# Two whole gate tiles instead of one at each change of head pair in TensorE's order

## The edit

A stretch of `tiles` gate tiles has 16 * tiles matmuls. The weight of its second unit is set so that this unit gets 32 of them in place of 16; the others share what is left. In a stretch of 5 tiles and 20 units (the first unit has none) each of the other 18 units goes from 64/18 to 48/18 gate matmuls, in one of 6 tiles from 80/18 to 64/18. The first stretch, that of the first head pair, and the final tile are as they were. The second tile of the two comes before the same PV as the first.

```diff
@@ chunk_counts
         u0, c0 = len(out), out[-1] if out else 0
         w = [0.0 if h and i == 0 else 1.0 + (0.7 if u0 + i in scored else 0.0) for i in range(n)]
         if h:
-            w[1] = sum(w[2:]) * 16.0 / (16 * tiles - 16)
+            w[1] = sum(w[2:]) * 32.0 / (16 * tiles - 32)
         out += [c0 + int(round(16 * tiles * sum(w[:i + 1]) / sum(w))) for i in range(n)]
     return out
```

## The program it belongs to

```python
def layer(x, pos, ...):
    z = rms_norm(x, norm_g) @ w_in                       # 2048 -> 7168
    q, k, v, ga, u, vc, gb = split(z)
    oa = dilated_attention(rope(q), rope(k), v)          # 16 heads x 64, windows (128,1) (512,4) (2048,16)
    oc = gelu(u) * spatial_mix(layer_norm(gelu(vc)))     # 8 groups x 128 channels
    a = oa * silu(ga)                                    # the gate of the attention half
    c = oc * silu(gb)                                    # the gate of the other half
    return x + concatenate([a, c]) @ w_out
```

## Baseline

| | before |
|---|---|
| time, median of 2 runs (us) | 988.37 (979.82 and 996.92) |
| the profiled execution (us) | 978.83 |
| span of the profiled core (us) | 977.3 |
| spans of the 8 cores (us) | 958.6 to 977.3 |
| TensorE busy (us, share) | 886.8, 91% |
| VectorE busy (us, share) | 577.3, 59% |
| ScalarE busy (us, share) | 372.2, 38% |
| GpSimd busy (us, share) | 141.0, 14% |
| TensorE's share of the chain that ended last | 61% |
| granted TensorE clock, mean of the core | 0.971 |

### Profiler output for the unedited kernel

One profiled execution on the slowest core, in us unless ns is written; L12 is line 12 of the kernel. 1 busy time (PEld: TensorE's weight loads), 2 busy tenths in 40 slices (PEclk: granted clock), 3 DMA queues, 4 the chain that ended last, 5 costly groups with the idle time before them and its releaser, 6 DMA issues.

```text
span 977.3 us, 17316 instructions; the slowest of 8 cores (958.6 to 977.3 us)
## 1 busy us (share of the span) xinstructions
PE 886.8 (91%) x5828; PEld 501.3 (51%) x5878; DVE 577.3 (59%) x1049; ACT 372.2 (38%) x574; POOL 141.0 (14%) x184
## 2 busy tenths in 40 slices
PE   3789998999998999699799979988978999899997
PEld 1334443444554564244466756656756666544442
DVE  1385457768679762067746646776757777523344
ACT  4471264522121103254411210366657777511112
POOL 4000000000000000032310211133423433100000
PEclk9999998999998999799799999999979999999999
DMA  9999561514162359920399797886997959324422
GB/s 199 205 253 195 163 207 41 152 47 143 33 196 95 110 123 195 196 48 1 44 186 171 135 156 113 186 147 150 167 183 147 209 104 221 135 87 172 172 110 74
DMA packets 99525, 138.55 MB, mean 142 GB/s; under 512 B 38544, under 2 KB 82704, under 8 KB 95072
## 3 DMA queue, kind: packets, MB, share of 16 engines
q0 software_dynamic: 45056, 55.53, 37.9%
q1 hardware_dynamic: 51584, 77.51, 25.7%
q10 hardware_dynamic: 2800, 4.40, 1.3%
HBM read 166.40 MB, written 26.54 MB: 197 GB/s over the span
## 4 chain that ended last, share of the span: by engine, by line
PE 61%; DMA 14%; DVE 10%; ACT 7%; issue 7%; POOL 1%; DVEq 0%; ACTq 0%; POOLq 0%; SPq 0%
PE ps L888 21%; PE ps L1031 13%; PE ps L890 11%; DMA arena<-w_in 10%; PE ps L985 6%; PE ps L972 3%; PE ps L953 3%; DMA arena<-cvt 2%; ACT arena L1054 2%; DVE arena L1395 2%; ACT arena L1151 1%; DVE arena L1402 1%; PE ps L825 1%; DVE arena L1356 1%; ACT L1157 1%
## 5 line engine op out<-in xcount | busy, mean ns | idle before, releaser
L888 PE MATMUL ps<-arena 128*128 128x352 bf16 (+2 forms) x1607 | 285.5, 336 | 0.5
L890 PE MATMUL ps<-arena 128*128 128x512 bf16 (+1 forms) x934 | 214.2, 384 | 10.3 <-DMA arena<-w_in 8.4
L888 PEld LDWEIGHTS ps<-arena 128*128 128x128 bf16 x1616 | 160.3, 100 | 116.9 <-issue 4.5
L890 PEld LDWEIGHTS ps<-arena 128*128 128x128 bf16 (+1 forms) x960 | 93.7, 99 | 122.4 <-issue 15.8
L985 PE MATMUL ps<-arena 128*128 128x352 bf16 (+1 forms) x704 | 131.9, 315 | 4.8 <-DMA arena<-w_in 3.5
L1031 PE MATMUL ps<-arena 128*128 128x512 bf16 (+1 forms) x565 | 123.8, 379 | 2.5 <-DVE arena L1465 1.9
L1151 ACT ACTIVATE arena<-ps 128x512 bf16<-128x512 f32 x160 | 95.2, 597 | 65.7 <-PE ps L953 64.5
L1031 PEld LDWEIGHTS ps<-arena 128*128 128x128 bf16 (+1 forms) x576 | 55.8, 97 | 70.4 <-issue 2.5
L985 PEld LDWEIGHTS ps<-arena 128*128 128x128 bf16 x704 | 67.5, 99 | 38.0 <-issue 7.7
L1469 DVE TENSOR_TENSOR arena<-arena 128x512 bf16<-128x512 bf16 x120 | 53.7, 452 | 51.3 <-ACT arena L1151 49.9
L972 PE MATMUL ps<-arena 128*128 128x128 bf16 (+2 forms) x736 | 63.0, 215 | 16.1 <-DVE arena L1465 12.9
(11 more groups left out here) (136 smaller groups left out, 882.1 us busy)
## 6 DMA issues: line engine op xcount, KB each, us to landing
arena<-xt_halo SPq DMA_DIRECT2D x16, 1024.0 KB, 9.9
arena<-w_in POOLq DMA_DIRECT2D x8, 2048.0 KB, 30.1
vscr<-arena SPq DMA_DIRECT2D x48, 192.0 KB, 5.4
arena<-ckt POOLq DMA_DIRECT2D x16, 512.0 KB, 8.9
arena<-cvt POOLq DMA_DIRECT2D x16, 512.0 KB, 9.8
arena<-w_in POOLq DMA_DIRECT2D x8, 1024.0 KB, 16.2
arena<-x_own SPq DMA_DIRECT2D x8, 1024.0 KB, 5.4
y_own<-arena SPq DMA_DIRECT2D x8, 1024.0 KB, 4.5
```

The lines of the kernel that those rows point to most:

```text
L888: ins = E.matmul(out=nbank(k)[:, 0:nt], lhsT=W[:, j, b * 128:(b + 1) * 128], rhs=xnT[:, j, t0:t0 + nt], start=(j == 0), stop=(j == 15))
L890: ins = E.matmul(out=nbank(k)[0:nt, :], lhsT=xnT[:, j, t0:t0 + nt], rhs=W[:, j, :], start=(j == 0), stop=(j == 15))
```

## Measured

Slower: a run takes 0.91% more time than it did.

The kernel with two whole tiles at the pair change is slower by 0.9%: the ratio of its times to those of the kernel before is 1.0091, with a 95% interval of 1.0062 to 1.0119. In microseconds that is about 987 against 979. The medians of all runs lie closer, 987.84 (13 runs) and 986.39 (12 runs), because in part of the executions of either kernel the cores of one half of the chip or of both ran at a lower clock; the ratio leaves those out.

A forecast was written before the change was run, and what follows sets the result against it. TensorE was taken as the limit in the attention stretch. Removed waits of -12.9 us and new waits of +3.5 us sum to -9.4 us on the profiled 979 us: about 970 us, range 961 to 982 us.

The forecast's parts named there:

- slower by over 2%: Whole kernel: the case of a time more than 2% above the profiled 979 us, chance 0.04.
- A second tile covers the wait for the copies: At seven pair changes, a second tile of 2.29 us outlasts first value-step waits of 1.84 us, 2.0 at most.
- No matmul is added, so what is covered is gained: At pair changes, matmuls come from between units; each of 18 units loses 0.89 matmul, 0.13 us of about 1.35 us.
- New waits of 0.5 us at each change, 3.5 us: Value steps at pair changes wait for masks as VectorE does copies, gate products and closing products in a row: +3.5 us.
- Gate weights needed earlier: Gate tiles drawn forward need weights some 5 us earlier; two or three late loads plus mask costs give about 990 us.
- The gain of 12.9 us: First value steps at all seven pair changes stop waiting for VectorE's second copy of the old pair's sums: -12.9 us.

## Looking back

### Why the prediction was wrong

It forecast 970 us (961 to 982), 1% less, and gave slower by over 2% only as a remote case. The time is 0.9% more, about 987 us against 979.

The main cause is a third tile that finds both gate banks taken. With two whole tiles at the pair change, the next gate matmul waits for the gate product of the first of them, seven times 2.9 us, 20.4 us in all, where the kernel before lost 12.9 us. Two things hold that product. It stood in VectorE's order behind the mask of a unit whose scores TensorE issues only after both tiles: putting the product ahead of that mask, with everything else of the change kept, brought the waits to 11.9 us and the ratio to the kernel before from 1.0091 to 0.9907. The same reordering with one tile at the change gave 1.0003, so it counts only where a third tile waits. (At equal clock the reordered kernel with two tiles is level with the one before: 216.8 us of attention units against 215.8.) The 11.9 us that are left are ScalarE's sequence, two table loads, two copies and an exponential ahead of the tanh that the product needs.

Point by point:

- *A second tile covers the wait for the copies: right.* It takes 2.3 us, the waits were 1.84 us each, and all 12.9 us went.
- *No matmul is added, so what is covered is gained: the step that failed.* It took the first wait behind the copies for the end of the cost. The two tiles push all of the following score steps back, and with them the exponential, the mask and the product on which the next tile hangs. The prediction didn't ask how many gate banks there are and what frees them, though the release of the bank is a wait in the code of the gate matmul.
- *New waits of 0.5 us at each change, 3.5 us: the term that was mis-sized.* They were 20.4 us at the gate matmul, and the value steps' waits for masks rose from 3.2 to 6.3 us (core 7). The price was a guess about VectorE's load, when VectorE was idle for 2.6 us in the middle of the wait: it was held by its order and by ScalarE, not by its work.
- *The clock: left out.* Behind the longer idle pieces TensorE was granted the lower level, and the mean clock of the attention units fell to between 0.94 and 0.97, from 0.97 to 1.00. Filling the idle pieces with matmuls that do nothing brought it to 0.99 and made the attention units 4.1 us shorter, about 5.6 without the 1.5 us that the added matmuls cost at the first change. The Trainium skill ("TensorE: Matmul & The Clock Gate", Part 1) says that activity releases the throttle and idling brings it on. The trace agrees at the change shown: 1.00 over the two tiles, 0.52 behind the idle piece; on one core two such pieces passed without it. The Trainium skill (the same page, Terms) prices the lower clock at half the time spent there. By that the step from 0.94 to 0.99, about 24 us less at the low level, would be worth 12 us, an estimate; the run gave about 5.6, and the measurement decides.
- *Gate weights needed earlier: the way to slower that was named, and not what happened.* No core of the changed kernel waited for gate weights in the attention units, while four cores of the kernel before did, 3.1 to 3.5 us each. The runs don't show what removed these waits.

The two parts can be set apart on the one core that ran the attention units at full clock before (core 4). There they grew by 19.4 us, from 215.8 to 235.2. With the idle pieces filled they took 230.1 us, 1.5 of them the cost of the filling itself. So about 13 of the 19 us are there with hardly any lower clock, and 6 to 7 come with it.

The gain of 12.9 us wasn't to be had in full in any case. With the third tile started two units later, 13.0 us of waits were left, 7.8 of them at score steps that wait for ScalarE, and the time was that of the kernel before (0.9997). ScalarE's sequence there holds two table loads of 1.28 us. The Trainium skill ("ScalarE: Activation LUTs", What ACT_TABLE_LOAD costs) states about 1283 ns for a load, and the trace agrees. The Trainium skill (the same section) adds a drain of about 1380 ns to each; here the load starts 0.02 us after the exponential ahead of it ends and the first copy 1.30 us after the load starts, so the drain isn't seen in this chain, and the measurement decides. Best was the size between: with 24 gate matmuls at the change, the waits came to 9.3 us and the ratio to 0.9905. At equal clock that is 3.5 us less than the kernel before.

### What to carry to other kernels

Before you move filler work (here the gate matmuls) into a wait, follow it to the next piece of filler: which buffer does that need, who frees it, and does the freeing operation stand, in its engine's order, behind something that the filler itself delays? A wait that disappears at one place is worth only what the next one on the same sequence leaves, so count the idle time of the whole passage before and after, and try a size between. And when a change lengthens single idle pieces of TensorE, look at the granted clock behind them: it adds to the loss. When two versions differ by 1%, compare cores at equal clock too, or the clock is taken for the gain of the new order.

### What the runs showed of the hardware

- Idle pieces of about 3 us, one at each pair change, went with a mean granted clock of 0.94 to 0.96 over the attention units on seven cores and 0.97 on one. With pieces of 1.7 us (the product ahead of the mask) all cores had 0.99 to 1.00, while the kernel before, with 1.84 us, had 1.00 on one core and 0.97 or 0.98 on seven. With the third tile two units later no piece at a pair change was over 1.2 us, and the clock was still only 0.95 to 0.98. So the length of the single piece doesn't settle it, and the runs don't show what does.
- A mean clock of 0.94 in place of 0.99 cost about 5.6 us of 234, about half of what the lower speed of the matmuls would say.
- At the pair changes shown, ScalarE took 5.29 us from the start of its first table load to the first tanh, in the kernel before (766.88 to 772.17), in the changed one and with the product ahead of the mask alike, whatever TensorE was given to do meanwhile.
